# A hybrid decoder layer: convolution outputs loaded one block ahead, output products spread over all packs, FFN activation in its own step

**Trace summary.** How to read it: one execution, slowest core, us unless ns; L and a number is a source line. 1 busy time by engine, 2 the same in 40 slices (tenths; PEclk the granted TensorE clock), 3 DMA queues, 4 the chain that set the end, 5 groups by cost and what they waited for, 6 DMA issues and landing times. The chain is left out here.

```text
span 2485.9 us, 55093 instructions; the slowest of 8 cores (2461.6 to 2485.9 us)
## 1 busy us (share of the span) xinstructions
PE 2188.4 (88%) x18771; PEld 1445.3 (58%) x18771; DVE 1189.0 (48%) x2733; ACT 1256.5 (51%) x1942; POOL 715.9 (29%) x642
## 2 busy tenths in 40 slices
PE   7888888977858988888888888999999999999998
PEld 7444444455535565555555556666666666666665
DVE  0465665536736444434331234555555555555554
ACT  1345444446647888888889832333233233322222
POOL 0542884034524423232221323111111111111111
PEclk9999999978989999999999999999999999999999
DMA  8851445256767220202031133000000000000000
GB/s 230 164 172 58 134 134 128 47 124 105 133 117 144 67 81 27 72 27 64 19 105 67 64 150 156 34 29 32 34 32 28 30 34 35 35 35 35 35 18 35
DMA packets 62779, 190.68 MB, mean 77 GB/s; under 512 B 10384, under 2 KB 34328, under 8 KB 59352
## 3 DMA queue, kind: packets, MB, share of 16 engines
q1 hardware_dynamic: 53168, 138.40, 17.0%
q0 software_dynamic: 9344, 48.77, 10.7%
HBM read 172.99 MB, written 61.60 MB: 94 GB/s over the span
## 5 line engine op out<-in xcount | busy, mean ns | idle before, releaser
L978 ACT ACTIVATE m_PT<-m_slot 128x1024 bf16<-128x1024 f32 (+2 forms) x768 | 723.2, 975 | 187.7 <-PE m_slot L877 68.3
L1313 ACT ACTIVATE f_A<-f_ring,pv 128x256 f32<-128x256 f32 x352 | 166.4, 473 | 722.4 <-PE f_ring L1278 722.4
L1357 DVE SCALAR_TENSOR_TENSOR f_t<-f_ring,pv,f_A 128x256 f32<-128x256 f32 x352 | 170.1, 483 | 451.4 <-ACT f_A L1313 451.4
L871 PE MATMUL m_slot<-m_qS,arena_k 128*128 128x512 bf16 (+3 forms) x1152 | 331.9, 363 | 60.2 <-ACT m_PT L978 48.1
L903 PEld LDWEIGHTS m_sum<-arena_w,m_PT 128*128 128x128 bf16 x5424 | 259.3, 99 | 137.3 <-issue 23.5
L903 PE MATMUL m_sum<-arena_w,m_PT 128*128 128x65 bf16 x5424 | 291.3, 196 | 18.7 <-DVE m_tmp L1025 13.3
L1084 POOL TENSOR_TENSOR mf_x1t<-mf_x1t,m_tmp 128x256 f32<-128x256 f32 x128 | 92.6, 724 | 350.8 <-DVE m_tmp L1025 350.7
L1359 DVE SCALAR_TENSOR_TENSOR f_t<-f_ring,pv,f_t 128x256 f32<-128x256 f32 x352 | 170.3, 484 | 38.9 <-DVE f_t L1357 2.7
L1400 POOL TENSOR_TENSOR mf_x1t<-mf_x1t,mf_tmpo 128x512 f32<-128x512 f32 x22 | 27.5, 1273 | 544.4 <-DVE mf_tmpo L1338 544.4
L422 PE MATMUL p_big<-p_hT,arena_q 128*128 128x512 bf16 x768 | 177.1, 380 | 0.0
L941 PE MATMUL m_sum<-mf_arena_t 128*128 128x512 bf16 x448 | 153.2, 383 | 25.8 <-DMA mf_arena_t<-mixc_scratch 23.6
(11 more groups left out here) (266 smaller groups left out, 4026.3 us busy)
## 6 DMA issues: line engine op xcount, KB each, us to landing
p_wr<-w_ada POOLq DMA_DIRECT2D x8, 2304.0 KB, 11.7
w_ffn_scratch<-w_ffn POOLq DMA_DIRECT2D x22, 768.0 KB, 11.5
arena_x<-x SPq DMA_DIRECT2D x32, 512.0 KB, 8.3
mf_arena_t<-x SPq DMA_DIRECT2D x32, 512.0 KB, 10.7
out<-mf_arena_t SPq DMA_DIRECT2D x32, 512.0 KB, 2.9
mf_x1t<-out SPq DMA_DIRECT2D x11, 1024.0 KB, 5.0
out<-mf_x1t SPq DMA_DIRECT2D x11, 1024.0 KB, 4.3
p_wr<-w_ada SPq DMA_DIRECT2D x4, 2048.0 KB, 12.5
```

The source lines that it names most:

```text
L871: m = E.matmul(out=o, lhsT=ksT[:, g, kt * 128:(kt + 1) * 128], rhs=qS[:, h, c0:c1], start=(i == 0), stop=not dg, skip_group_check=True)
L978: E.activation(out=PT[p % 3][:, 0:n], in_=slot[p % len(SLOTB)][:, 0:n], func=AF.Exp).then_inc(s_exp, 1)
L1313: E.activation(out=A0[k % 3][:], in_=ring[place["G", fb, c] % 4][:, 0:TBF], func=AF.Identity, scale=fw(0, c)).then_inc(s_A, 1)
L1357: E.scalar_tensor_tensor(out=tt[k % 3][:], in0=G[:, 1:TBF + 1], scalar=fw(1, c), in1=A0[k % 3][:], op0=ALU.mult, op1=ALU.add).then_inc(s_t ...
```

**Starting point.**

| what | value |
|---|---|
| time, median of 3 runs | 2504.19 us (2487.8 to 2666.76) |
| the profiled execution's own time | 2487.49 us |
| its span on the slowest core | 2485.9 us (cores 2461.6 to 2485.9) |
| PE, ACT, DVE, POOL busy, whole span | 88%, 51%, 48%, 29% |
| PE, ACT busy in 1000 to 1100 us | 88.25, 85.39 us |
| PE busy and granted clock, 700 to 800 us | 73.44 us, 0.85 |
| PE busy and granted clock, 800 to 900 us | 90.62 us, 1.00 |
| PE busy and granted clock, 1900 to 2100 us | 191.40 of 200 us, 1.00 |
| one FFN step on ACT: tap 0 (L1313), SiLU (L1316) | 473, 406 ns |
| one FFN step on DVE: tap 1, tap 2, product (L1357, L1359, L1366) | 483, 484, 415 ns |

**Computes.**

```python
h = rms_norm(x, norm1_g) * (1 + sc1) + sh1
q, kc_raw, vc_raw, ks, vs, kw, vw, g_logit, gate_b, gate_c, xin = split(h @ w_in)
attn = nsa_mixer(...)   # compressed, selected and window branches, sigmoid-gated sum
conv = gate_b * causal_dwconv(gate_c * xin, conv_mix_w)
mixed = concatenate([group_rms_norm(attn, attn_out_g, 8), group_rms_norm(conv, conv_out_g, 8)])
x = x + g1 * (mixed @ w_out)
h2 = rms_norm(x, norm2_g) * (1 + sc2) + sh2
g_pre = causal_dwconv(h2 @ w_ffn_gate, conv_ffn_w)      # three taps
x = x + g2 * ((silu(g_pre) * (h2 @ w_ffn_up)) @ w_ffn_down)
```

**Modification.** In `plan`, the second M fill of a block moves from the first S unit to the W unit 6. The 64 products of the X fills no longer start at fixed S units; they are placed at even distances over all packs from the first S unit to the end of the last one. On SyncE's queue, the load of `mixc` (the convolution outputs) for block tb is issued in iteration tb rather than tb+1, after a wait for the last X of block tb-2. In the FFN, ScalarE's SiLU and VectorE's product of step k are done in step k, not k+1; the two squares of the next block are put in two steps rather than one; the modulation of each transposed tile is cut into pieces around the product; and the four readings of the down accumulators come in steps 2 to 5, each after the product, instead of two each in steps 3 and 4 of the loop. TensorE's own order in the FFN is the same in both kernels, and so is this function, which says which down products follow step c:

```diff
--- before.py
+++ after.py
@@ -117,21 +117,29 @@
     for tb in range(NTB):
         fills += [("B", tb, 0, at["W", tb, 3]), ("B", tb, 1, at["W", tb, 7])]
         if tb > 0:
-            fills += [("M", tb - 1, 0, at["W", tb, 5]), ("M", tb - 1, 1, at["S", tb, 0])]
-            fills += [("X", tb - 1, i, at["S", tb, 1 + 6 * i // 8]) for i in range(8)]
+            fills += [("M", tb - 1, 0, at["W", tb, 5]), ("M", tb - 1, 1, at["W", tb, 6])]
     fills += [("T", 0, 0, at["S", NTB - 1, 5]), ("T", 0, 1, at["S", NTB - 1, 5]), ("M", NTB - 1, 0, at["S", NTB - 1, 6])]
+
+    spread = {}
+    for tb in range(1, NTB):
+        room = range(first[at["S", tb, 0]] + 1, last[at["S", tb, 7]] if tb + 1 < NTB else first[at["S", tb, 6]])
+        for n in range(64):
+            spread.setdefault((tb - 1, n // 8), []).append(room[n * len(room) // 64])
+    fills += [("X", tb, i, packs[points[0]][0][0]) for (tb, i), points in spread.items()]
     fills.sort(key=lambda f: f[3])
     before = {}
     for f, (kind, tb, i, u) in enumerate(fills):
+        if kind == "X":
+            for p in sorted(set(spread[tb, i])):
+                mine = [kc for kc, q in enumerate(spread[tb, i]) if q == p]
+                before.setdefault(p, []).append((f, mine[0], mine[-1] + 1))
+            continue
         points = list(range(first[u] + 1, first[u + 1] + 1 if u + 1 in first else last[u] + 1))
         assert points, (kind, tb, i)
-        mine = [g for g in range(len(fills)) if fills[g][3] == u]
+        mine = [g for g in range(len(fills)) if fills[g][3] == u and fills[g][0] != "X"]
         k, n = mine.index(f), len(mine)
         points = points[k * len(points) // n:max((k + 1) * len(points) // n, k * len(points) // n + 1)]
-        parts = min(len(points), 8) if kind == "X" else 1
-        for q in range(parts):
-            lo, hi = 8 * q // parts, 8 * (q + 1) // parts
-            before.setdefault(points[-1] if parts == 1 else points[q], []).append((f, lo, hi))
+        before.setdefault(points[-1], []).append((f, 0, 8))
     ten, held, place, prev = [], [], {}, {}
 
     def begin(key):
@@ -1134,9 +1142,12 @@
                             if tb + 1 < NTB:
                                 load_qA(tb + 1)
                                 E.dma_start(out=ftab[(tb + 1) % 2][:], in_=ftab_d[tb + 1]).then_inc(s_ft[(tb + 1) % 2], 16)
+                            if tb < NTB:
+                                if tb > 1:
+                                    E.wait_ge(s_rel, t_fill("X", tb - 2, 7) + 1)
+                                E.dma_start(out=mixc[tb % 2][:], in_=mixc_s[:, :, tb * TB:(tb + 1) * TB].rearrange("c p t -> p c t")).then_inc(s_mixc[tb % 2], 16)
                             if tb > 0:
                                 v = tb - 1
-                                E.dma_start(out=mixc[v % 2][:], in_=mixc_s[:, :, v * TB:(v + 1) * TB].rearrange("c p t -> p c t")).then_inc(s_mixc[v % 2], 16)
                                 for ti in range(4 * v, 4 * v + 4):
                                     if ti < 4:
                                         E.wait_ge(s_wo, ti + 1)
@@ -1295,38 +1306,51 @@
 
                     @block.scalar
                     def _(E):
-                        def prep(fb):
+                        def square(fb, s):
                             i = fb % 3
                             E.wait_ge(s_x1[i], 16 * (fb // 3 + 1))
                             if fb > 1:
-                                E.wait_ge(s_ssq, NS * (fb - 1))
+                                E.wait_ge(s_ssq, NS * (fb - 2) + s + 1)
                                 E.wait_ge(s_rstd, fb - 1)
-                            for s in range(NS):
-                                E.activation(out=junk[:, s, :], in_=x1t[i][:, s, :], func=AF.Square, accum_out=ss[:, s:s + 1]).then_inc(s_ssq, 1)
-
-                        for k in range(NFB * NFF + 1):
+                            E.activation(out=junk[:, s, :], in_=x1t[i][:, s, :], func=AF.Square, accum_out=ss[:, s:s + 1]).then_inc(s_ssq, 1)
+
+                        for k in range(NFB * NFF):
                             fb, c = k // NFF, k % NFF
-                            if k < NFB * NFF:
-                                E.wait_ge(s_g, k + 1)
-                                if k >= 3:
-                                    E.wait_ge(s_t1, k - 2)
-                                E.activation(out=A0[k % 3][:], in_=ring[place["G", fb, c] % 4][:, 0:TBF], func=AF.Identity, scale=fw(0, c)).then_inc(s_A, 1)
-                            if k >= 1:
-                                E.wait_ge(s_t2, k)
-                                E.activation(out=tt[(k - 1) % 3][:], in_=tt[(k - 1) % 3][:], func=AF.Silu).then_inc(s_silu, 1)
-                            if c == sq_at(fb) and fb + 1 < NFB:
-                                prep(fb + 1)
+                            E.wait_ge(s_g, k + 1)
+                            if k >= 3:
+                                E.wait_ge(s_t1, k - 2)
+                            E.activation(out=A0[k % 3][:], in_=ring[place["G", fb, c] % 4][:, 0:TBF], func=AF.Identity, scale=fw(0, c)).then_inc(s_A, 1)
+                            E.wait_ge(s_t2, k + 1)
+                            E.activation(out=tt[k % 3][:], in_=tt[k % 3][:], func=AF.Silu).then_inc(s_silu, 1)
+                            if fb + 1 < NFB and 0 <= c - sq_at(fb) < NS:
+                                square(fb + 1, c - sq_at(fb))
 
                     @block.vector
                     def _(E):
-                        def mod_h(fb, i):
-                            E.wait_ge(s_tp, 2 * (fb - 1) + i + 1)
+                        def mod_h(fb, i, f):
+                            if f == 0:
+                                E.wait_ge(s_tp, 2 * (fb - 1) + i + 1)
                             b = ring[place["T", fb, i] % 4][:].bitcast(BF16).rearrange("p (f t) -> p f t", f=4)
-                            for f in range(4):
-                                fc = 4 * i + f
-                                d = E.tensor_scalar(out=hTs[fb % 2][:, fc, 2:TBF + 2], in0=b[:, f, :], scalar1=ab[:, 8 + fc:9 + fc], scalar2=mod[:, 8 + fc:9 + fc],
-                                                    op0=ALU.mult, op1=ALU.add)
-                            d.then_inc(s_hT, 1)
+                            fc = 4 * i + f
+                            d = E.tensor_scalar(out=hTs[fb % 2][:, fc, 2:TBF + 2], in0=b[:, f, :], scalar1=ab[:, 8 + fc:9 + fc], scalar2=mod[:, 8 + fc:9 + fc],
+                                                op0=ALU.mult, op1=ALU.add)
+                            if f == 3:
+                                d.then_inc(s_hT, 1)
+
+                        def between(fb, c):
+
+                            if fb + 1 < NFB and c - 1 in t_at(fb):
+                                mod_h(fb + 1, t_at(fb).index(c - 1), 2)
+
+                        def afterwards(fb, c):
+
+                            if fb + 1 < NFB and c in t_at(fb):
+                                mod_h(fb + 1, t_at(fb).index(c), 0)
+                                mod_h(fb + 1, t_at(fb).index(c), 1)
+                            if fb + 1 < NFB and c - 1 in t_at(fb):
+                                mod_h(fb + 1, t_at(fb).index(c - 1), 3)
+                            if fb > 0 and 2 <= c <= 5:
+                                read_down(fb - 1, c - 2)
 
                         def read_down(fb, i):
                             if i == 0:
@@ -1349,32 +1373,26 @@
 
                         E.wait_ge(s_sqo, 2 * NTB)
                         E.tensor_reduce(out=ssq[:], in_=sqo[:], axis=AX.X, op=ALU.add).then_inc(s_red, 1)
-                        for k in range(NFB * NFF + 1):
+                        for k in range(NFB * NFF):
                             fb, c = k // NFF, k % NFF
-                            if k < NFB * NFF:
-                                G = ring[place["G", fb, c] % 4]
-                                E.wait_ge(s_A, k + 1)
-                                E.scalar_tensor_tensor(out=tt[k % 3][:], in0=G[:, 1:TBF + 1], scalar=fw(1, c), in1=A0[k % 3][:], op0=ALU.mult, op1=ALU.add).then_inc(s_t1, 1)
-                                E.wait_ge(s_t1, k + 1)
-                                E.scalar_tensor_tensor(out=tt[k % 3][:], in0=G[:, 2:TBF + 2], scalar=fw(2, c), in1=tt[k % 3][:], op0=ALU.mult, op1=ALU.add).then_inc(s_t2, 1)
-                            if k >= 1:
-                                fp, cp = (k - 1) // NFF, (k - 1) % NFF
-                                E.wait_ge(s_silu, k)
-                                E.wait_ge(s_u, k)
-                                if k - 1 >= NA:
-                                    E.wait_ge(s_dn, k - NA)
-                                E.tensor_tensor(out=act[(k - 1) % NA][:], in0=ring[place["U", fp, cp] % 4][:, 0:TBF], in1=tt[(k - 1) % 3][:], op=ALU.mult).then_inc(s_actd, 1)
+                            G = ring[place["G", fb, c] % 4]
+                            E.wait_ge(s_A, k + 1)
```

(15 more changed lines are left out.)

**Estimate beforehand.** Attention was taken as limited by TensorE and ScalarE together, the FFN by TensorE. From 2488 us, -47 us in attention and +30 us in the FFN gave 2471 us; the forecast was 2472 us, range 2440 to 2512 us.

**After the run.** Change in run time: +2.3%.

The changed kernel is slower: the ratio to the kernel before is 1.0229, with a 95% interval of 1.0175 to 1.0283; whether the loss is over 2% the interval leaves open. The profiled execution took 2546.8 us, against 2487.49 us. The medians of all runs, 2590.86 us after (2546.8 to 2720.53) and 2550.41 us before, hold disturbed executions; the ratio leaves those out.

A forecast was written before the change was run, and what follows sets the result against it.

The forecast's parts named there:

- -47 us in the attention: Attention stage: sum of -24 us for the load wait, -8 us for the clock, -15 us for even spreading.
- +30 us in the FFN: FFN: +3.2 us for late readings, less near 1.2 us gained, net +2.0 us per block, times 15.
- the early load: Attention: issuing the convolution-output load a block earlier removes its 23.6 us wait, -24 us.
- the spreading: Attention: spreading output products evenly removes part of TensorE's waits for the exponentials (largest row 40.8 us), estimated -15 us.
- TensorE's clock in the FFN: FFN: the prediction's sum has no term for a change in TensorE's clock.
- waits at the transposed tiles: FFN: product in its own step and modulation split around it gain near 1.2 us per block.
- the wait for the readings: FFN: fourth reading of the down accumulators ends near 2052.5 us, delaying the next gate product, +3.2 us per block.
- The rival that the prediction named: Whole kernel: spreading gives nothing and the FFN's serial chain costs over 4 us per block, 2515 us; no separate chance.
- the 8 us for the clock beside it: Attention: granted clock 0.85 in the 100 us around the load wait recovers once the gap closes, -8 us.

**Why the prediction was wrong.**

The prediction was 2472 us, in a range of 2440 to 2512 us, and the kernel came out 2.3% slower than before, at 2546.8 us in the profiled execution. It expected -47 us in the attention and +30 us in the FFN. Measured on the slowest core: -16.4 and +75.7 us. The sum is off by 76 us, and these steps failed: 31 us in the attention (the early load with its clock, and the spreading, taken too large), 26 us for TensorE's clock in the FFN, which was put at nothing, and 16 us for waits at the transposed tiles that were taken to go; 3 us are left for the wait for the readings, which was foreseen.

**The main cause of the slowdown** is the place of the four readings of the down accumulators (VectorE takes each finished sum of the block before out of PSUM), together with VectorE's product of SiLU and up result, which now waits for SiLU in its own step. The fourth reading stands behind the product of step 5, and TensorE begins the next block's down products in that same step, the fourth of which may not overwrite its accumulator before the reading. The third product waits for the third reading in the same way. TensorE waits 67.0 us for the two in 15 blocks, and its clock falls to 1.2 GHz within the second wait (0.50 in 2006 to 2012 us; windows of 12 us at the same place in eleven blocks between 1590 and 2285 us have means of 0.75 to 0.79). With the readings put two each behind the products of steps 2 and 3, and nothing else undone, the kernel went from 1.0229 to 0.9828 of the time before, and the FFN from 1112.4 to 1012.9 us. With the readings moved later and nothing else changed, TensorE waited 22.0 us for them and kept its clock, so it takes the late readings and the new product together. The Trainium skill, "TensorE: Matmul & The Clock Gate", section "Architectural detail: the array is 16× 32×32, not 1× 128×128", says that VectorE and ScalarE take their queues strictly in order. The trace agrees: the last down product of the block before had ended at 1997.02 us, and yet the fourth reading started at 2006.75 us, 0.34 us behind the start of the product that stands ahead of it.

**The wait for the readings: right.** The prediction said that the fourth reading would come late behind the products and hold up TensorE by 3.2 us per block, 48 us in all (its own two times, 2053.6 and 2050.48 us, are 3.1 us apart). Before, the timeline of a block had two smaller waits at this place:

```profile
2045.37 1.04 PE L1284 MATMUL f_ring<-f_hT,mf_arena_e 128*128 128x256 bf16 x8 [0.50 <-DVE f_act L1366]
...
2047.87 1.04 PE L1284 MATMUL f_ring<-f_hT,mf_arena_e 128*128 128x256 bf16 x8 [0.57 <-DVE f_act L1366]
```

That is 1.07 us times 15, or 16 us; 67.0 less 16 is 51 us, or 3.4 us per block. The rival that the prediction named, a serial chain (tap, tap, SiLU, product) of over 4 us per block, is not what came: with the readings put back the chain was still there, and TensorE waited for the product 1.4 us in all.

**The clock: the step that was missing.** The +30 us in the FFN was worked out as if TensorE kept its clock through a longer wait. It did not: the granted clock was 0.95 in 1700 to 2300 us, against 1.00 before. Of the 75.7 us, waits make 49.2 (91.5 in place of 42.3), and 26.5 are left for it; TensorE's busy time in the FFN grew by 26.2 us for the same products. Against the kernel with the readings put back it is 32.5 us (99.5 less 67.0). The prediction did use the clock where it helped, in the attention, and not where a new wait would cost it. The Trainium skill, "TensorE: Matmul & The Clock Gate", section "HAM oscillation — how this bites in real kernels", describes a loop whose wait sends the clock down in each round, so that the cost is paid as often as the loop turns. The trace agrees, as the clock fell in each of the eleven blocks whose windows were read.

**The waits at the transposed tiles: mis-sized.** The prediction took 1.2 us per block off, 18 us, for the product done earlier and the modulation cut in pieces. The product's waits did go (35.7 to 0.3 us). But the last quarter of each tile was put behind the product, which is behind SiLU, and the waits for it went from 6.6 to 24.5 us. Before, 42.3 less 16 us stood at these places, which is 26, in pairs of 0.53 and 0.22 us at each tile; after, 24.5, in single waits of 0.80 us. One pair of the kernel before, then one wait of the changed kernel:

```profile
2078.26 1.05 PE L1278 MATMUL f_ring<-f_hT,mf_arena_t 128*128 128x258 bf16 x8 [0.53 <-DVE f_act L1366]
...
2079.54 1.04 PE L1284 MATMUL f_ring<-f_hT,mf_arena_t 128*128 128x256 bf16 x8 [0.22 <-DVE mf_hT L1327]
```

```profile
2039.49 1.04 PE L1295 MATMUL f_ring<-mf_hT,mf_arena_t 128*128 128x256 bf16 x8 [0.80 <-DVE f_hT L1335]
```

So the gain was 2 us and not 18. With the last quarter moved ahead of the product as well, the 24.5 us fell to 0.3, the FFN became another 27.0 us shorter, and the kernel took 0.9731 of the time before (0.9707 to 0.9754). So the new place of SiLU and product was a gain; what stood around them made the loss.

**The early load: right in kind, too large.** The load of the convolution outputs was issued a block earlier, and the 23.6 us wait for it did go. It was read on one core and taken off the whole. In the profiled execution before, only four of the eight cores had it:

| before, core | 0 | 1 | 2 | 3 | 4 | 5 | 6 | 7 |
|---|---|---|---|---|---|---|---|---|
| wait for the load, us | 0 | 21.3 | 23.6 | 0 | 19.4 | 0 | 21.9 | 0 |
| last weighted sum begins, us | 1420.8 | 1435.5 | 1438.5 | 1411.1 | 1430.3 | 1413.4 | 1435.5 | 1415.1 |

The cores without it ended their attention at up to 1420.8 us, 17.7 us ahead of the slowest. That is about what a cure of the four could bring, and after the change the slowest core ended at 1422.1 us. The 23.6 us, and the 8 us for the clock beside it, should have been held against the cores without the wait. The clock beside it came back in part: the granted clock in 700 to 800 us was 0.85 before and 0.90 after. And the x tiles, whose load is as late as it was, now hold up the work: GpSimd waited 26.1 us for them, and a wait of TensorE of 4.57 us goes back to one of these.

**The even spreading: no gain by itself.** Placing the output products evenly was estimated at -15 us, from the 40.8 us of waits for exponentials; 35.0 us of these are left. With the spreading alone the kernel took 1.0006 of the time before (0.9981 to 1.0032), and TensorE's longest wait for the load of the convolution outputs was no shorter (24.4 us). In the changed kernel the unit sums wait 12.2 us for PSUM banks that output products hold, where they waited 9.2 us for banks of other units before. With the early load beside the spreading the stage was 6 us shorter than with the load alone; one execution of each, with cores 20 us apart, does not make that sure.

**What to carry to other kernels.**

When work is moved to a later step on an engine that is off the critical path, look up in which step the critical engine needs it, and count everything that stands ahead of it in that engine's queue: here four readings of 0.68 us each cost 67 us of waits, because the last two had to pass a chain through another engine first, and some 30 us more by the clock. A piece that someone waits for belongs into the gap of the chain, ahead of the instruction that waits, as the last quarter of the modulation showed (27.0 us). And before a wait read on the slowest core is taken off the time, look at the cores that don't have it: where the slowest core sets the time, the slowest of those without the wait bounds the gain (1420.8 us here).

**What the runs showed of the hardware.**

The clock of TensorE held through a lone idle time in each block and fell in a pair of close ones. In the kernel before with only the readings moved later, one idle time of up to 1.7 us in each block, beside others of up to 0.8 us, left the granted clock at 1.00 in 1700 to 2300 us. In the changed kernel, 1.71 and 2.71 us with one product of 0.38 us between them took it to 0.50. The second of these is longer than any of the other kernel, but it had lasted only some 1.1 us when the clock fell (an estimate from the 0.98 in 2004 to 2006 us and the end of the product at 2004.87 us). Whether it is the nearness of the two or their sum that counts, no run separates. From the gate products behind them to the next down products it then took 3.27 us (2009.66 to 2012.93 us), where the same stretch took 1.78 us before (2050.48 to 2052.26 us). The Trainium skill, "TensorE: Matmul & The Clock Gate", section "Part 1: The HAM clock gate (the "warmup" mystery)", gives 1.2 and 2.4 GHz as the two states; the 0.50 and 1.00 of the windows are these. And TensorE waited 19.4 to 23.6 us for one and the same DMA load on four cores of an execution, and not at all on the other four.
